# Four group norms of y computed together and applied behind the second projection slab, with the samples' state updates spread over more slabs

## The chip, the cores and the metric

The kernel runs on one core of a Trainium2 chip. The metric is the device time of one launch in microseconds, as the median of several runs. The core has five engines that run side by side and meet at semaphores: PE (matrix multiplications into eight PSUM banks), DVE (elementwise and reductions), ACT (functions of one input, copies out of PSUM), POOL (here it mostly issues DMAs) and SP (issues the weight loads). PEld is PE's weight load, which overlaps its multiplications.

## The reference

One layer of a decoder runs for a prompt of 256 tokens and for 8 samples of one token each, with shared weights (width 1024, float32). What matters here is branch B, a Mamba-2 scan whose output y has 2048 channels in 4 groups of 512, and the merge of the two branches:

```python
y = y.reshape(b, l, D_INNER) * jax.nn.silu(z)
yg = y.reshape(b, l, SSM_GROUPS, D_INNER // SSM_GROUPS)
yg = yg * lax.rsqrt(jnp.mean(yg * yg, axis=-1, keepdims=True) + EPS)
y = yg.reshape(b, l, D_INNER) * w['g_ssm']
...
m = sigmoid(ga) * (o_att @ w_pa) + sigmoid(gb) * (y_ssm @ w_pb)
x = x + gt1 * (m @ w_o)
h2 = rms_norm(x) ...          # then a router and 16 experts of width 512
```

For each sample the scan is one step on a state of 32 heads x 64 x 128 (1 MB): the state is decayed, gets x times B added, is written back, and is multiplied with C and summed to the sample's y.

## The kernel before, in words

All activations lie with channels on the 128 partitions and the 264 tokens (256 of the prompt, 8 samples) along the free axis. A slab is 128 output channels: 8 matmuls of 128x128 weights against 128x264 activations, each of which the profile shows as two instructions.

The program builds one list, `jobs` (L246 to L295), and PE, ACT and DVE each walk it in order and do what is theirs in each job. So a job's place in the list is its place in the queue of each of the three engines, and a wait in one job holds up all later jobs of that engine. Jobs with a PSUM result get one of seven banks in rotation (L299 to L306), so PE can start a job only when the job seven places earlier in the rotation has been read out (`start`, L1689). From the expert stage on the banks are named by hand: the gather of the first tokens (L2089) writes banks 5 and 6, and PE waits at L2063 until the last job in each of those two has been read.

The stretch of the change lies between the scan and the second projection:

- `g` 0 to 15: the slabs of the two gates (PE L1794, ACT takes the sigmoid out of PSUM at L1085).
- `ssm` 0 to 7: one sample's state each. ACT spreads x times B into a single buffer (L1079, 16 copies, after the state before has used each half), DVE updates the state (L1471), multiplies it with C (L1475) and sums (L1480). POOL moves the states through three buffers: its list (L842 to L847) is store state b (L844), and for b from 1 to 5 load state b + 2 (L829), for which the store of state b - 1 must have landed. After the last state DVE adds the skip term (L1484), POOL writes y of the samples to memory and reads it back in the other layout (L850, L852).
- `yp` 0 to 3: the norm of one group of 512 channels of the prompt's y. PE sums squares over partitions and channels with a matrix of ones (L2023, two matmuls that give every partition the sum), ACT takes the root (L1087), DVE the reciprocal (L1495) and then scales the group's four blocks of y by gain and factor (L1497).
- `pa` 0 to 7: the slabs of the projection of branch A (PE L2017); DVE multiplies them with the gate out of PSUM (L1513).
- `ys`, `yn`: the same norm for the samples (DVE L1488 to L1490; PE L2026, ACT L1089, DVE L1502 to L1508), once their y has come back from memory.
- `sw`: small matmuls for the router's shift (PE L1965 to L1970). Then `pb` 0 to 7, the slabs of the projection of branch B, 16 matmuls each (PE L2035), the first of which waits for all norms.

Their order before is: ssm 0, g0, yp0, ssm 1, g1, g2, ssm 2, yp1, g3, ssm 3, g4, yp2, ssm 4, g5, g6, ssm 5, yp3, g7, ssm 6, g8, g9, ssm 7, g10 to g15, pa0 to pa6, ys, pa7, yn, sw, pb0 and on.

The weights of these slabs come through six 1 MB slots of a ring, loaded by SP in the order of use; a slot is loaded again when PE has done the last slab that uses it (L630 to L632). The loads of `pb` also wait until all states have landed (L625 to L627), since POOL and SP share the DMA engines.

Of the kernel before, what the change touches and what calls it, by code (L numbers as in the profile page):

```python
# [14 lines left out]
ALU = mybir.AluOpType  # L15
ACT = mybir.ActivationFunctionType
# [3 lines left out]
NP, NS = 256, 8  # L20
T = NP + NS
# [30 lines left out]
def build(nc, t):  # L52
    ctx = ExitStack()
    with ctx:
# [225 lines left out]
            jobs += [("y", a, 6), ("y", a, 7)]  # L280
        jobs += [("fs", i) for i in range(4)]
        merge = [("g", i) for i in range(16)] + [("pa", i) for i in range(8)]
        for g in range(SG):
            merge.insert(1 + 3 * g, ("yp", g))
        for i, j in enumerate(merge):
            if i % 2 == 0 and i // 2 < NS:
                jobs += [("ssm", i // 2)]
            jobs += [j] + ([("ys",)] if j == ("pa", 6) else [])
        jobs += [("yn",), ("sw",)]
        jobs += [("pb", i) for i in range(4)] + [("shr", i) for i in range(4)] + [("pb", i) for i in range(4, 8)]  # L290
        for i in range(8):
            jobs += [("o", i)]
# [218 lines left out]
        def release(eng, ins, j):  # L511

            b, n = bank_of[j]
            ins.then_inc(bank_read[b], 1)
            eng.wait_ge(bank_read[b], n)
# [369 lines left out]
        def _(act):  # L885
# [48 lines left out]
            for j in jobs:  # L934
# [147 lines left out]
                elif k == "g":  # L1082
                    if j[1] == 8:
                        act.wait_ge(o_small, 16 * 9)
                    release(act, fn(gT[:, j[1], :], ps[:, 0:T], ACT.Sigmoid), j)  # L1085
                elif k == "yp":
                    release(act, fn(rs[:, j[1], 0:NP], ps[:, 0:NP], ACT.Sqrt, bias=epsc[:], scale=SG / DI), j)  # L1087
                elif k == "yn":
                    release(act, fn(sm2[:, 32:64], ps[:, 0:32], ACT.Sqrt, bias=epsc[:], scale=SG / DI), j)  # L1089
                elif k == "shr":  # L1090
                    f, n = j[1] % 2, (NS, 1)[j[1] // 2]
                    release(act, fn((shrow, shrow_p)[j[1] // 2][:, 512 * f:512 * f + 512], ps[0:n, :], ACT.Copy), j)
                    act.sem_inc(shdiff_rows, 1)
                    if j[1] == 3:
                        act.dma_start(sh_d, shrow_p).then_inc(rows_out, 16)
                elif k == "o":
                    i = j[1]
                    if i == 0:
                        act.sem_inc(xf_read, 2)
                        act.wait_ge(gsc_ready, 1)  # L1100
                        act.wait_ge(rows_out, 32)
                        act.dma_start(shq, sh_d.rearrange("o (q c) -> (o q) c", c=KD)).then_inc(shq_in, 16)
                    act.wait_ge(x_new, i + 1)
                    fn(hT[:, i, 0:NP], xT[:, i, 0:NP], ACT.Copy, scale=gsc[:, i, NS:NC]).then_inc(xgp_ready, 1)
                    act.wait_ge(xs_new, i + 1)
                    if i >= 4:
                        act.wait_ge(lg_done, (i - 4) // 2 + 1)
                    fn(sqr[:, i % 4, :], xT[:, i, :], ACT.Square).then_inc(sq2_ready, 1)
                elif k == "hx":
                    a, f, (t0, n) = j[1], j[2], TOK[j[1]]  # L1110
                    act.wait_ge(rstd_ready, 2)
                    rows = h2tok[a].rearrange("s (k p) -> s k p", k=KD)[:, :, 64 * f:64 * f + 64]
                    release(act, fn(rows, ps[0:n, :].rearrange("s (p k) -> s k p", k=KD), ACT.Copy, scale=rstd[0:n, a:a + 1]), j)
                    if f == 1:
                        act.dma_start(h2_d[t0:t0 + n, :], h2tok[a]).then_inc(rows_out, 16)
                elif k == "lgt":
                    act.wait_ge(lg_done, 4)
                    fn(lgs, sbank[:, 0:T], ACT.Copy).then_inc(lgs_ready, 1)
                    act.wait_ge(lgt_done, 1)
                    fn(rw[0][:, 0:2], logits[:, 0:2, NE], ACT.Sqrt, bias=epsc[:], scale=1.0 / D)  # L1120
                    fn(rw[0][0:NS, 2:3], logits[0:NS, 2, NE:NE + 1], ACT.Sqrt, bias=epsc[0:NS], scale=1.0 / D).then_inc(sd_ready, 1)
                    act.wait_ge(sd_ready, 1)
                    fn(sdiag, ident[0:NS, 0:NS], ACT.Copy, scale=rw[0][0:NS, 2:3]).then_inc(sdiag_ready, 1)
                elif k == "rk":
                    act.wait_ge(d21_ready, 1)
                    fn(rw[5], rw[4], ACT.Exp).then_inc(rk_exp, 1)
# [69 lines left out]
        def _(dve):  # L1196
# [55 lines left out]
            for j in jobs:  # L1252
# [232 lines left out]
                elif k == "ys":  # L1485
# [3 lines left out]
                    link(v.tensor_tensor(xdt, ys, ys, ALU.mult))  # L1489
                    link(v.tensor_reduce(sm2[:, 0:32].rearrange("p (g b) -> p g b", g=SG),  # L1490
                                         xdt.rearrange("p (g c) b -> p g b c", g=SG), AX.X, ALU.add), y_sq)
                elif k == "yp":
                    g = j[1]
                    read_out(dve, j)
                    link(v.reciprocal(rs[:, g, 0:NP], rs[:, g, 0:NP]))  # L1495
                    for c in range(4 * g, 4 * g + 4):
                        ins = v.scalar_tensor_tensor(yT[:, c, 0:NP], yT[:, c, 0:NP], vec[:, 64 + c:65 + c], rs[:, g, 0:NP],  # L1497
                                                     ALU.mult, ALU.mult)
                    link(ins, y_ready)
                elif k == "yn":  # L1500
                    read_out(dve, j)
                    link(v.reciprocal(sm2[:, 32:64], sm2[:, 32:64]))  # L1502
                    link(v.tensor_tensor(yT[:, :, NP:T], yT[:, :, NP:T],
                                         vec[:, 64:64 + NXB].unsqueeze(2).to_broadcast([128, NXB, NS]), ALU.mult))
                    for g in range(SG):
                        y4 = yT[:, 4 * g:4 * g + 4, NP:T]
                        r4 = sm2[:, 32 + NS * g:40 + NS * g].unsqueeze(1).to_broadcast([128, 4, NS])
                        ins = v.tensor_tensor(y4, y4, r4, ALU.mult)  # L1508
                    link(ins, y_ready)
                elif k == "pa":  # L1510
                    ps, i = filled(dve, j), j[1]
                    read_out(dve, ("g", i))
# [169 lines left out]
        def _(pe):  # L1682
# [38 lines left out]
            for j in jobs:  # L1721
# [287 lines left out]
                elif k == "pa":  # L2009
# [5 lines left out]
                    for c in range(KD):  # L2015
                        w = slot(slots_of(j)[c // 4])[:, c % 4, 128 * (i % 4):128 * (i % 4) + 128]
                        ins = mm(ps[:, 0:T], w, attT[:, c, :],  # L2017
                                 start=c == 0, stop=c == KD - 1)
                elif k == "yp":
                    for q in range(2):  # L2020
                        b = 2 * j[1] + q
                        pe.wait_ge(yp_sq, b + 1)
                        ins = mm(ps[:, 0:NP], onesf[:], u[:, 2 * b, 0:NP], start=q == 0, stop=q == 1)  # L2023
                elif k == "yn":
                    pe.wait_ge(y_sq, 1)
                    ins = mm(ps[:, 0:32], onesf[:], sm2[:, 0:32], start=True, stop=True)  # L2026
                elif k == "pb":
# [2 lines left out]
                        landed(s)  # L2030
                    for c in range(NXB):
                        if i == 0 and c == 0:
                            pe.wait_ge(y_ready, SG + 1)
                        w = slot(("pb", i // 2, c // KD))[:, c % KD, 128 * (i % 2):128 * (i % 2) + 128]
                        ins = mm(ps[:, 0:T], w, yT[:, c, :], start=c == 0, stop=c == NXB - 1)  # L2035
                elif k == "o":
# [231 lines left out]
```

## Time and profile before

| | us |
|---|---|
| median of 3 runs | 774.36 |
| lowest, highest | 774.11, 777.66 |
| the profiled execution, its own time | 773.63 |
| its span, first to last instruction | 772.0 |

| engine | busy us | share of the span |
|---|---|---|
| PE | 730.3 | 95% |
| PEld | 500.8 | 65% |
| DVE | 377.9 | 49% |
| ACT | 291.7 | 38% |
| POOL | 97.8 | 13% |

Times in the trace are counted from the first instruction of the span; 1.6 us of the launch lie outside it. A share of busy time is a mean over stages with different limits, and a matmul's end is modelled, so PE at 95% has less room than it seems in one stage and more in another. The granted clock of PE is 0.997 over the span.

### The profile page before, as it was taken

Reading aid. Unit: us, or ns where it says so; the run is one execution under the profiler, and the core shown is the slowest. Engines: PE = TensorE matmul, PEld = TensorE weight load, DVE = VectorE, ACT = ScalarE, POOL = GpSimd, SP = SyncE. Lnnn points to the kernel's source line nnn. Section 1 sums busy time; section 2 is a strip of 40 time slices with the busy share of each in tenths; the row PEclk is TensorE's granted clock in tenths of the full one; section 3 lists DMA queues with packets and bytes.
Section 4 is the critical chain, followed back from the end, with each engine's and each line's share of the span. In section 5 each row is a group of like instructions: output and inputs, shape, how many; then the busy total and the mean of one; then the engine's idle time right before and its main releaser. Section 6 shows DMA issues by size and latency. Waiting matters only on the chain.

```text
span 772.0 us, 12380 instructions
## 1 busy us (share of the span) xinstructions
PE 730.3 (95%) x4469; PEld 500.8 (65%) x4469; DVE 377.9 (49%) x952; ACT 291.7 (38%) x686; POOL 97.8 (13%) x169
## 2 busy tenths in 40 slices
PE   3899998999999989999989999999999999999986
PEld 3475687778785667888877888887634344434433
DVE  1364337777674087587999311112513244324423
ACT  3221157656775223667876001012522122212202
POOL 4331021122110113430111000000010000000000
PEclk9999999999999999999999999999999999999998
DMA  9997374979785621349999797467999999999991
GB/s 313 330 346 226 115 205 153 327 234 321 243 296 176 216 60 60 117 124 367 378 292 336 257 345 272 146 265 294 338 420 422 415 423 422 417 421 421 418 383 60
DMA packets 88649, 219.47 MB, mean 284 GB/s; under 512 B 11990, under 2 KB 55598, under 8 KB 75145
## 3 DMA queue, kind: packets, MB, share of 16 engines
q1 hardware_dynamic: 73360, 181.71, 64.3%
q0 software_dynamic: 7840, 31.67, 12.1%
q10 hardware_dynamic: 7384, 5.25, 2.2%
q8 instruction: 38, 0.62, 0.3%
q14 instruction: 27, 0.21, 0.1%
HBM read 207.07 MB, written 13.22 MB: 285 GB/s over the span
## 4 chain that ended last, share of the span: by engine, by line
PE 70%; DMA 8%; DVE 7%; ACT 6%; issue 4%; SPq 1%; ACTq 1%; POOLq 1%; POOL 0%; DVEq 0%
PE bank L1794 16%; PE bank L2127 13%; PE bank L2035 7%; PE bank L2152 6%; PE bank L2043 4%; PE bank L1704 4%; PE bank L1787 3%; PE bank L2017 3%; DMA conv_out<-in_w_mod 3%; DMA arena<-in_w_up 3%; PE bank L2181 2%; PE bank L1744 2%; DMA arena<-in_state_ssm 2%; DVE arena L1471 1%; ACT arena L1079 1%
## 5 line engine op out<-in xcount | busy, mean ns | idle before, releaser
L1794 PE MATMUL bank<-h_normed,weight_ring 128*128 128x264 f32 x1024 | 237.4, 388 | 2.2 <-ACT conv_work L1087 2.2
L1794 PEld LDWEIGHTS bank<-h_normed,weight_ring 128*128 128x128 f32 x1024 | 191.2, 190 | 37.3 <-issue 4.2
L2127 PE MATMUL bank<-arena,h_normed 128*64 128x512 f32 x136 | 60.3, 594 | 0.0
L2035 PE MATMUL bank<-y_T,weight_ring 128*128 128x264 f32 x256 | 57.4, 386 | 0.4 <-DVE y_T L1508 0.4
L2035 PEld LDWEIGHTS bank<-y_T,weight_ring 128*128 128x128 f32 x256 | 48.5, 190 | 8.7 <-issue 0.5
L1592 DVE TENSOR_TENSOR arena<-arena,bank 128x512 f32<-128x512 f32 x8 | 8.4, 1052 | 85.6 <-PE bank L2127 85.6
L1704 PE MATMUL bank<-identity,arena 128*128 128x128 f32 (+5 forms) x218 | 30.6, 281 | 13.4 <-ACT arena L903 9.5
L1079 ACT ACTIVATE arena<-conv_out,early_small 128x128 f32<-128x128 f32 x128 | 38.3, 387 | 11.3 <-DVE arena L1471 10.2
L2152 PE MATMUL bank<-arena 128*64 128x512 f32 x88 | 39.2, 595 | 0.0
L1395 DVE SCALAR_TENSOR_TENSOR conv_work<-conv_work,conv_out 128x288 f32<-128x288 f32 x72 | 37.8, 525 | 2.5
L872 POOL DMA_INDIRECT h_normed<-h_scratch,token_rows x7 | 7.1, 1018 | 248.7 <-DVE token_rows L1559 135.1
L2127 PE MATMUL bank<-conv_out,h_normed 128*64 128x512 f32 x76 | 34.7, 594 | 2.6 <-DMA arena<-in_w_up 2.5
L1704 PEld LDWEIGHTS bank<-identity,arena 128*128 128x128 f32 (+5 forms) x218 | 26.1, 149 | 17.1 <-issue 11.2
L1133 ACT ACTIVATE h_normed<-bank,conv_tails 128x128 f32<-128x128 f32 x64 | 17.4, 383 | 51.4 <-PE bank L1704 47.9
L2127 PE MATMUL bank<-weight_ring,h_normed 128*64 128x512 f32 x112 | 31.7, 592 | 0.0
L2017 PE MATMUL bank<-att_T,weight_ring 128*128 128x264 f32 x128 | 28.9, 387 | 1.6 <-ACT arena L1085 1.6
L1787 PE MATMUL bank<-h_normed,weight_ring 128*64 128x264 f32 x256 | 29.8, 388 | 0.0
L2043 PE MATMUL bank<-arena,weight_ring 128*128 128x264 f32 x128 | 29.4, 388 | 0.0
L1517 DVE TENSOR_TENSOR arena<-arena,bank 128x264 f32<-128x264 f32 x8 | 3.4, 430 | 51.9 <-PE bank L2035 51.9
L2127 PEld LDWEIGHTS bank<-arena,h_normed 128*64 128x64 f32 x136 | 18.3, 137 | 16.0 <-issue 16.0
L2017 PEld LDWEIGHTS bank<-att_T,weight_ring 128*128 128x128 f32 x128 | 24.2, 190 | 6.1 <-ACT arena L1085 2.0
L1599 DVE SCALAR_TENSOR_TENSOR x_residual<-bank,conv_out,x_residual 128x256 f32<-128x256 f32 x56 | 26.3, 477 | 3.2 <-PE bank L2181 2.7
(407 smaller groups left out, 1227.8 us busy)
## 6 DMA issues: line engine op xcount, KB each, us to landing
weight_ring<-in_w_in SPq DMA_DIRECT2D x36, 1024.0 KB, 6.2
weight_ring<-in_w_mod SPq DMA_DIRECT2D x22, 1024.0 KB, 9.7
arena<-in_w_down SPq DMA_DIRECT2D x11, 1024.0 KB, 23.8
arena<-in_w_gate SPq DMA_DIRECT2D x10, 1024.0 KB, 14.0
weight_ring<-in_w_down SPq DMA_DIRECT2D x10, 1024.0 KB, 14.7
weight_ring<-in_w_up SPq DMA_DIRECT2D x9, 1024.0 KB, 25.0
arena<-in_state_ssm POOLq DMA_DIRECT2D x8, 1024.0 KB, 11.3
out_ssm_sample<-arena POOLq DMA_DIRECT2D x8, 1024.0 KB, 8.8
```

The source lines that it names most:

```text
L1079: ins = fn(bx[:, NST * c:NST * c + NST], bc[:, b, 0, :], ACT.Copy, scale=xdt[:, c, b:b + 1])
L1133: ins = fn(xg[:, c, :], banks[5 + h][:, 128 * q:128 * q + 128], ACT.Identity, bias=shq[:, c:c + 1])
L1395: link(v.scalar_tensor_tensor(acc, x[:, w:w + XO], vec[:, 104 + 24 * w + i:105 + 24 * w + i], acc, ALU.mult, ALU.add), conv_ready if w == ...
L1599: v.scalar_tensor_tensor(xT[:, c, 0:NP], comb_bank(c)[:, 0:NP], modT[:, 40 + c, NS:NC], xT[:, c, 0:NP], ALU.mult, ALU.add)
L1704: return tr(out, x, ident[0:k, 0:k])
L1787: ins = mm(ps[64 * x:64 * x + 64, 0:T], slot(s)[:, c, o:o + HD], hT[:, c, :], start=c == 0, stop=c == KD - 1, tile_position=(0, 64 * x))
L1794: ins = mm(ps[:, 0:T], w, hT[:, c, :], start=c == 0, stop=c == KD - 1)
L2017: ins = mm(ps[:, 0:T], w, attT[:, c, :], start=c == 0, stop=c == KD - 1)
L2035: ins = mm(ps[:, 0:T], w, yT[:, c, :], start=c == 0, stop=c == NXB - 1)
L2043: ins = mm(ps[:, 0:T], slot(s)[:, c, 128 * (i % 2):128 * (i % 2) + 128], gT[:, c, :], start=c == 0, stop=c == KD - 1)
L2127: ins = mm(banks[i][BLK * e:BLK * e + BLK, :], xg[:, 4 * h + c, BLK * e:BLK * e + BLK], ws[e][c], start=h == 0 and c == 0, stop=h == 1 and ...
L2152: ins = mm(banks[2 + q][BLK * e:BLK * e + BLK, :], aT[:, 2 * h + c, BLK * e:BLK * e + BLK], ws[e][c][:, 512 * q:512 * q + 512], start=h == ...
```

## The change

One job `yp` now stands ahead of g0 and sums the squares of all four groups, each group in a strip of 32 partitions of one bank: 8 matmuls with 32 columns of ones. ACT takes one root and DVE one reciprocal of 128x256. Four jobs `yb` behind pa1 spread each group's factors from one row of its strip to all partitions with a matmul of 32 rows, and DVE scales y with the factors out of PSUM. State b stands ahead of g(2b - 1), so state 7 ahead of g13 where it was ahead of g10. `ys` stands behind pa3 and `yn` behind pa5; the multiplication of the samples' y with the gain moves into `ys`, and the four multiplications with the factors become one. The list has one job with a bank more than before.

The order after the change is: ssm 0, yp, g0, ssm 1, g1, g2, ssm 2, g3, g4, ssm 3, g5, g6, ssm 4, g7, g8, ssm 5, g9, g10, ssm 6, g11, g12, ssm 7, g13 to g15, pa0, pa1, yb0 to yb3, pa2, pa3, ys, pa4, pa5, yn, pa6, pa7, sw, pb0 and on.

```diff
         merge = [("g", i) for i in range(16)] + [("pa", i) for i in range(8)]
-        for g in range(SG):
-            merge.insert(1 + 3 * g, ("yp", g))
-        for i, j in enumerate(merge):
-            if i % 2 == 0 and i // 2 < NS:
-                jobs += [("ssm", i // 2)]
-            jobs += [j] + ([("ys",)] if j == ("pa", 6) else [])
-        jobs += [("yn",), ("sw",)]
+        ahead = {("g", max(2 * b - 1, 0)): [("ssm", b)] for b in range(NS)}
+        ahead[("g", 0)] += [("yp",)]
+        behind = {("pa", 1): [("yb", g) for g in range(SG)], ("pa", 3): [("ys",)], ("pa", 5): [("yn",)]}
+        for j in merge:
+            jobs += ahead.get(j, []) + [j] + behind.get(j, [])
+        jobs += [("sw",)]
...
                 elif k == "yp":
-                    release(act, fn(rs[:, j[1], 0:NP], ps[:, 0:NP], ACT.Sqrt, bias=epsc[:], scale=SG / DI), j)
+                    release(act, fn(rs[:, 0, 0:NP], ps[:, 0:NP], ACT.Sqrt, bias=epsc[:], scale=SG / DI), j)
...
+                    link(v.tensor_tensor(ys, ys, vec[:, 64:64 + NXB].unsqueeze(2).to_broadcast([128, NXB, NS]), ALU.mult))
                 elif k == "yp":
-                    g = j[1]
                     read_out(dve, j)
-                    link(v.reciprocal(rs[:, g, 0:NP], rs[:, g, 0:NP]))
+                    link(v.reciprocal(rs[:, 0, 0:NP], rs[:, 0, 0:NP]), y_ready)
+                elif k == "yb":
+                    ps, g = filled(dve, j), j[1]
                     for c in range(4 * g, 4 * g + 4):
-                        ins = v.scalar_tensor_tensor(yT[:, c, 0:NP], yT[:, c, 0:NP], vec[:, 64 + c:65 + c], rs[:, g, 0:NP],
+                        ins = v.scalar_tensor_tensor(yT[:, c, 0:NP], yT[:, c, 0:NP], vec[:, 64 + c:65 + c], ps[:, 0:NP],
                                                      ALU.mult, ALU.mult)
-                    link(ins, y_ready)
+                    release(dve, ins, j)
                 elif k == "yn":
                     read_out(dve, j)
                     link(v.reciprocal(sm2[:, 32:64], sm2[:, 32:64]))
-                    link(v.tensor_tensor(yT[:, :, NP:T], yT[:, :, NP:T],
-                                         vec[:, 64:64 + NXB].unsqueeze(2).to_broadcast([128, NXB, NS]), ALU.mult))
-                    for g in range(SG):
-                        y4 = yT[:, 4 * g:4 * g + 4, NP:T]
-                        r4 = sm2[:, 32 + NS * g:40 + NS * g].unsqueeze(1).to_broadcast([128, 4, NS])
-                        ins = v.tensor_tensor(y4, y4, r4, ALU.mult)
-                    link(ins, y_ready)
+                    y4 = yT[:, :, NP:T].rearrange("p (g c) b -> p g c b", g=SG)
+                    r4 = sm2[:, 32:64].rearrange("p (g b) -> p g b", g=SG).unsqueeze(2).to_broadcast([128, SG, 4, NS])
+                    link(v.tensor_tensor(y4, y4, r4, ALU.mult), y_ready)
...
                 elif k == "yp":
+                    pe.wait_ge(yp_sq, 2 * SG)
                     for q in range(2):
-                        b = 2 * j[1] + q
-                        pe.wait_ge(yp_sq, b + 1)
-                        ins = mm(ps[:, 0:NP], onesf[:], u[:, 2 * b, 0:NP], start=q == 0, stop=q == 1)
+                        for g in range(SG):
+                            ins = mm(ps[32 * g:32 * g + 32, 0:NP], onesf[:, 0:32], u[:, 4 * g + 2 * q, 0:NP], start=q == 0,
+                                     stop=q == 1, tile_position=(0, 32 * g))
+                elif k == "yb":
+                    pe.wait_ge(y_ready, 1)
+                    r = slice(32 * j[1], 32 * j[1] + 32)
+                    ins = mm(ps[:, 0:NP], ident[r, r.start:r.start + 1].to_broadcast([32, 128]), rs[r, 0, 0:NP], start=True,
+                             stop=True, tile_position=(r.start, 0))
...
                         if i == 0 and c == 0:
-                            pe.wait_ge(y_ready, SG + 1)
+                            for g in range(SG):
+                                read_out(pe, ("yb", g))
+                            pe.wait_ge(y_ready, 2)
```

## Rows read from the trace of the kernel before

**Rows 1.** Busy time by stretch; at the end clock, DMA share, GB/s.

```profile
344.00:438.00 94.00, 90.25 (x444) 77.52 (x441) 80.24 (x91) 62.44 (x164) 12.29 (x22) 1.00 1.03 344
...
556.00:746.00 190.00, 185.25 (x974) 75.43 (x971) 62.85 (x196) 41.45 (x100) 7.12 (x7) 1.00 1.01 418
```

**Rows 2.** The chain that ended last, 340 to 450 us (start, length, what).

```profile
388.62 14.14 DMA arena<-in_state_ssm
```

**Rows 3.** Waits of PE's weight loads, 340 to 452 us.

```profile
PEld bank L1794 <- ACT conv_work L1087: 2.6, 1, 2.6
PEld bank L2017 <- ACT arena L1085: 2.0, 1, 2.0
```

**Rows 4.** Timeline of PE, 338 to 452 us (start, length).

```profile
355.31 1.03 PE L2023 MATMUL bank<-conv_out,ones 128*128 128x256 f32 x4
356.17 7.28 PE L1794 MATMUL bank<-h_normed,weight_ring 128*128 128x264 f32 x32
363.29 1.03 PE L2023 MATMUL bank<-conv_out,ones 128*128 128x256 f32 x4
...
445.07 1.94 PE L1965 MATMUL bank<-conv_out 128*128 128x16 f32 x16
...
448.36 4.02 PE L2035 MATMUL bank<-y_T,weight_ring 128*128 128x264 f32 x17 [0.41 <-DVE y_T L1508]
```

**Rows 5.** Timeline of DVE, the same stretch.

```profile
351.81 0.42 DVE L1463 TENSOR_TENSOR conv_out<-conv_out 128x256 f32<-128x256 f32 x1
...
364.22 1.75 DVE L1495 RECIPROCAL conv_work<-conv_work 128x256 f32<-128x256 f32 x1
366.01 1.67 DVE L1497 SCALAR_TENSOR_TENSOR y_T<-y_T,conv_out,conv_work 128x256 f32<-128x256 f32 x4
367.72 2.48 DVE L1471 SCALAR_TENSOR_TENSOR arena<-arena,sample_decays 128x1024 f32<-128x1024 f32 x2
...
374.76 2.48 DVE L1471 SCALAR_TENSOR_TENSOR arena<-arena,sample_decays 128x1024 f32<-128x1024 f32 x2
...
420.95 2.48 DVE L1471 SCALAR_TENSOR_TENSOR arena<-arena,sample_decays 128x1024 f32<-128x1024 f32 x2 [0.52 <-DVE arena L1480]
...
427.99 0.35 DVE L1484 SCALAR_TENSOR_TENSOR arena<-early_small,sample_decays,arena 128x128 f32<-128x128 f32 x1
...
442.75 0.38 DVE L1490 TENSOR_REDUCE small<-early_small 128x32 f32<-128x128 f32 x1
```

**Rows 6.** Timeline of POOL, the same stretch.

```profile
370.49 0.53 POOL L844 DMA_DIRECT2D out_ssm_sample<-arena  x1 [10.00 <-DVE arena L1471]
...
435.01 1.19 POOL L852 DMA_DIRECT2D y_T<-sy_scratch  x1 [5.83 <-issue]
```

**Rows 7.** By tile, issue to landing: states 3 and 4; 5 to 7.

```profile
DMA to landing us min/median/max: 10.4/10.6/10.8
...
DMA to landing us min/median/max: 12.5/12.7/14.1
```

**Rows 8.** The same for the stores of states 0 to 5.

```profile
DMA to landing us min/median/max: 7.7/8.8/9.7
```

**Rows 9.** The same for the samples' y read back.

```profile
DMA to landing us min/median/max: 5.8/5.8/5.8
```

**Rows 10.** The same for the weights of pa4 to pa7, 398.1 to 404.1 us.

```profile
DMA to landing us min/median/max: 6.6/16.2/19.5
```

**Rows 11.** Timeline of PE, 86 to 96 us, matmuls on a quarter of the array.

```profile
90.29 0.68 PE L1798 MATMUL bank<-conv_out,early_small 128*32 128x264 f32 x8
...
94.66 0.73 PE L1804 MATMUL bank<-conv_work 32*128 32x264 f32 x8
```

**Rows 12.** Timeline of PE and DVE where the expert stage starts.

```profile
546.93 0.94 PE L2093 MATMUL bank<-x_residual 128*128 128x128 f32 x6
...
547.84 0.17 DVE L1549 COPY conv_tails<-bank 128x16 f32<-128x16 f32 x1
...
547.97 3.65 PEld L2099 LDWEIGHTS bank<-conv_states,conv_out 128*128 128x128 f32 x32 [0.30 <-DVE conv_states L1234]
```

## The prediction

> **What bounds the kernel now.** I read the busy time by stretch first. From 344 to 438 us, the gates and the first projection, PE is busy 90.25 of 94 us and the DMA engines are full, share 1.03, at 344 GB/s; from 556 to 746 us, the experts, DMA is full again at 418 GB/s [rows 1]. Both at a granted clock of 1.00, the higher level (2.4 GHz), so the clock has no part in this. In the expert stage the bytes left after the start set the end, and each load there waits for a buffer that PE frees: what comes earlier or later at its start moves the end by about as much. So the change is priced in the stretch up to the first slab of the second projection, pb0, which starts at 448.36 [rows 4].
>
> Second, the waits of PE's weight loads: two stalls there, 2.6 and 2.0 us, both for a bank that ACT had yet to read [rows 3]. Third, the chain of waits: behind ACT stands DVE, and behind DVE the load of one state, 14.14 us from issue to landing [rows 2]. So the stretch has two bounds, PE's own work and the loop of the states (load, update, store, load again into the same buffer), and the change loosens the first more than the second.
>
> **The change part by part.** PE's work first. Two slabs take 363.29 - 356.17 = 7.12 us, one 3.56; a norm 356.17 - 355.31 = 0.86, four 3.44 [rows 4]. Before, slab 0 started one slab ahead of the first norm, at 355.31 - 3.56 = 351.75. Now `yp` stands there and needs the last square, which ends at 352.23 [rows 5]: a new wait of 0.5. `yp` itself is 16 instructions in four strips; eight instructions of that kind took 0.68 [rows 11], so I take 1.2. Above, it is bounded by four strips that take turns, 3.44. `yb` is eight instructions on quarters of the rows, 0.73 in their nearest row [rows 11].
>
> Rows 11 have PE going to a quarter tile and back, and eight instructions still cost about 0.7. The Trainium skill, TensorEngine Tiling (Array Packing), section Tiling Modes, says that a change of the tiling mode drains the engine, which speaks against this change with its two excursions; the rows include that drain, and by them it is small.
>
> Without any wait, slab 0 starts at 352.3 + 1.2 = 353.5, pa0 at 353.5 + 16 x 3.56 = 410.5, pa3 at 410.5 + 3 x 3.56 + 0.73 = 421.9, `yn` at 432.6. Two slabs and 0.2 for `yn` later it is 439.9; `sw` took 448.36 - 0.41 - 445.07 = 2.9 [rows 4], so pb0 starts at 442.8. That is 5.55 earlier than before: 4.6 of stalls and 1.0 of norms. It is the most that the change can give here.
>
> DVE loses little work: one norm cost a reciprocal of 1.75 and a scaling of 1.67 [rows 5]. One reciprocal is left in the states' stretch, so state 1 starts at 364.22 + 1.75 = 366.0 instead of 367.72, and from there states could follow each other every 374.76 - 367.72 = 7.04 [rows 5]: state 7 at 408.2. The four scalings go behind pa1 with a PSUM source, at the same 1.67; there they stand between state 7 and pa2 on DVE, 6.7 in all, and PE next needs a bank of theirs at pa5, some ten microseconds on: cost nothing.
>
> But the states must also be loaded. A store is issued 370.49 - 367.72 = 2.77 after its state starts [rows 5, 6], lands 7.7 to 9.7 later [rows 8], and only then is the load three states on issued. I take 9.7 for the store, since POOL takes a little time between landing and issue; 10.6 for loads 3 and 4; 14.1, the worst row, for load 5, which is again issued among the `pa` weights; 12.7 for 6 and 7 [rows 7]. Then, as starts on DVE:
>
> - state 1: 366.0, store landed 378.5; state 2: 373.0, store landed 385.5.
> - state 3: load issued 369.3, landed 379.9; DVE free 380.1. Starts 380.1, store landed 392.6.
> - state 4: 378.5 + 10.6 = 389.1 (DVE free 387.1), store landed 401.6.
> - state 5: 385.5 + 14.1 = 399.6 (DVE 396.1), store issued 402.4.
> - state 6: 392.6 + 12.7 = 405.3; DVE 406.6 decides.
> - state 7: issued behind state 5's store, 402.9; lands 415.6 (DVE 413.7).
>
> So state 7 starts at 415.6 instead of 420.95 [rows 5]. With 10.4 for every load it would be 411.8, with 14.1 for every one 419.2; 408.2 and 420.95 are the ends.
>
> A load of 1 MB took 10.4 to 14.1 in this stretch and a store 7.7 to 9.7 [rows 7, 8]. The Trainium skill, DMA: Bandwidth & Descriptors, section Anatomy of one DMA, gives 2.0 us plus bytes over 436 GB/s for one DMA of this path, an estimate of 4.4 here; by that the loop would never bind and the first rival would hold. The rows are more than twice it, with the engines full.
>
> What hangs on state 7. Before, from its start to the end of y 427.99 + 0.35 - 420.95 = 7.39 [rows 5]; to the issue of the read back 435.01 - 420.95 = 14.06 [rows 6]; 5.8 to land [rows 9]; three small instructions of `ys`, up to 0.38 each [rows 5], 1.0: 20.9 in all. Before, that was hidden: `yn` stood behind pa7. Now `yn` is two slabs earlier in PE's queue, and pa6, pa7 and `sw` are queued behind it. So pb0 starts no sooner than 20.9 + 0.2 + 7.12 + 2.9 = 31.1 after state 7: 415.6 + 31.1 = 446.7. It is 1.65 earlier than before, and 3.9 later than PE alone would allow. On the way PE also waits at pa3, for the bank of pa0, which DVE reads half a microsecond after y (423.5 against 421.9); that lies inside the same bound. DVE sits in `ys` meanwhile; pa4 and pa5 are queued behind it, and their banks are wanted only by pb1 and later. The root and reciprocal of `yn` lie beside pa6 and pa7.
>
> The weights of pa4 to pa7 landed by 404.1 + 19.5 = 423.6 [rows 10]. With DMA full, earlier states push them later, perhaps by 2; PE asks for them at 427.1 and waits anyway until 429.4 without loss. SP's wait for all states ahead of the `pb` loads ends five microseconds sooner; those loads had and have slack.
>
> Last, the bank. One job more turns the rotation by one, so the job of the ranks, the last one of all, moves from bank 4 to bank 5, and PE waits for bank 5 before the three filler matmuls at L2093. Before, these ran at 546.93 while DVE was still choosing, and the gather followed at 547.97; now they start when DVE has copied the ranks' counts, 547.84 + 0.17 = 548.01, and the gather behind them. Six instructions took 0.94 in all [rows 12], some 0.3 of it the tail of the last, an estimate: 0.7 later. The cover is gone; below, the loss is nothing, if the loads at the start of the experts hide it.
>
> Sum: -1.65 + 0.7 = -0.95 against the profiled execution's 773.63, so 772.7. The median stands 0.7 above that execution: 773.4.
>
> **The rivals.** First, **the states keep DVE's pace**: with DVE released sooner the loads are issued sooner and meet fewer weights, and state 7 starts by 412.6 or earlier. For it: loads 3 and 4 needed only 10.6 [rows 7], and PE's stalls go for certain. Against: the loop took 14.1 on the chain [rows 2], and DMA has no idle share. pb0 at 442.8, less the 0.7 of the gather: 4.85 faster, a median of 769.5, or 768.8 if the gather costs nothing.
>
> Second, on the other side, **the samples' norm stalls PE**: `yn` two slabs earlier, ahead of pa6, while state 7 comes hardly sooner. It decides from 448.36 - 31.1 - 0.7 = 416.5 on: state 7 later than that makes the kernel slower. For it: the DMA engines are full, so 5 us of states earlier means as much of other traffic in their way. With 14.1 for every load, state 7 at 419.2, it is +2.6, a median of 777.0; with state 7 where it was, 420.95, +4.4 and 778.8.
>
> Third, the four strips of `yp` take turns and cost 3.44: PE comes 2.2 later, but `yn` still waits, so the time stays at the forecast; only the first rival would shrink, to 2.6 faster.
>
> **How the numbers follow.** Forecast, state 7 between 412.6 and 418.5 and the gather at 0 to 0.7: 0.64. First rival 0.20, second beyond 418.5 0.16 (the third is inside the forecast). A measurement of this kernel can tell about 0.5%, 3.9 us, from no change. Faster by that needs 4.6 at pb0, state 7 by 412.6: the first rival, less a little for its weaker half, 0.17. Slower by that needs state 7 at 420.4 or later, most of the second rival: 0.12. Within: 0.71. Range: the ends 768.8 and 778.8 leave out next to nothing; with a tenth left out on each side, 769.6 to 777.6.
>
> **What would show it.** Right: no wait of PE's weight loads on ACT among the gates; state 7's update near 415; a wait of PE at `yn` of some 2 us and one at pa3; pb0 near 446.7; the fillers at L2093 behind DVE's copy at L1549. Wrong: state 7 by 412 with no wait at `yn`, or after 417; a wait of pa4 for its weights of more than 2 us; a `yp` of over 2 us; or a difference in the expert stage that the 0.7 doesn't explain.

## The result and the profile after

The changed kernel takes 778.31 us in the median of 22 runs (774.17 to 781.10), the kernel before 773.85 on the same chip (22 runs, 771.64 to 779.24): a ratio of 1.0051, 95% interval 1.0038 to 1.0064. That is slower by 0.5%, and outside the range of the prediction. The profiled execution took 780.34 us (span 778.7) at a mean granted clock of 0.988; the one before had 773.63, 772.0 and 0.997. Line numbers shift by a few lines; the jobs are named beside them.

This execution reaches the stretch 1.1 us earlier than the one before: its last square is at 350.72, where [rows 5] have 351.81. To compare a time of after with one of before, add 1.1.

First, busy time by stretch; the last three columns are the granted clock, the DMA share and GB/s.

```profile
344.00:436.00 92.00, 88.33 (x435) 74.90 (x434) 73.44 (x85) 50.49 (x154) 12.29 (x22) 0.98 1.02 342
436.00:440.00 4.00, 1.18 (x6) 0.73 (x5) 1.33 (x5) 0.00 (x0) 0.00 (x0) 0.88 0.70 162
440.00:444.00 4.00, 4.00 (x11) 3.17 (x11) 1.41 (x4) 1.57 (x2) 0.00 (x0) 0.50 0.01 4
...
553.00:558.00 5.00, 5.00 (x25) 5.00 (x25) 2.21 (x11) 1.02 (x2) 0.00 (x0) 0.50 0.94 337
```

PE is idle for most of 436 to 440, and right behind that the clock is 0.50, the lower of its two levels (1.2 GHz), while PE is busy all the time. The same shows from 553 to 558, in the gather. In the profiled execution before, the clock stayed at the higher level from 17 to 768 us, these places among them. A busy column alone hides this: it says 4.00 of 4.00, for 11 instructions, where 4 us at the higher level hold some 18 (32 take 7.28 us, below).

Second, the waits of PE's weight loads between 340 and 455 us.

```profile
PEld bank L2014 <- DVE arena L1510: 3.6, 1, 3.6
PEld bank L2029 <- issue: 3.2, 1, 3.2
```

The two waits on ACT of [rows 3] are gone; in their place stand one of `pa` (L2014) for a bank of DVE's and one of `yn` (L2029). Third, PE's timeline, the answer to [rows 4].

```profile
351.29 1.07 PE L2020 MATMUL bank<-conv_out,ones 128*32 128x256 f32 x16 [0.46 <-DVE conv_out L1462]
...
352.29 57.23 PE L1791 MATMUL bank<-h_normed,weight_ring 128*128 128x264 f32 x256
409.36 7.28 PE L2014 MATMUL bank<-att_T,weight_ring 128*128 128x264 f32 x32
416.57 0.71 PE L2025 MATMUL bank<-conv_work,identity 32*128 32x256 f32 x8
...
424.24 12.63 PE L2014 MATMUL bank<-att_T,weight_ring 128*128 128x264 f32 x48 [3.20 <-DVE arena L1510]
439.70 0.61 PE L2029 MATMUL bank<-small,ones 128*128 128x32 f32 x2 [2.82 <-DVE small L1489]
440.12 10.22 PE L2014 MATMUL bank<-att_T,weight_ring 128*128 128x264 f32 x32
...
452.90 2.27 PE L2040 MATMUL bank<-y_T,weight_ring 128*128 128x264 f32 x9
```

All 16 gates run in one go (57.23 us). `yp` costs 1.07 and `yb` 0.71. Then PE waits 3.20 at pa3 and 2.82 at `yn`, and pa6 and pa7 take 10.22 where pa0 and pa1 took 7.28. pb0 starts at 452.90, 454.0 on the scale of before: 5.6 later than its 448.36 instead of earlier.

Fourth, DVE's timeline: the last square, four starts of states, the end of y and the first instruction of `ys`.

```profile
350.72 0.42 DVE L1462 TENSOR_TENSOR conv_out<-conv_out 128x256 f32<-128x256 f32 x1
...
366.33 2.48 DVE L1470 SCALAR_TENSOR_TENSOR arena<-arena,sample_decays 128x1024 f32<-128x1024 f32 x2
...
389.04 2.48 DVE L1470 SCALAR_TENSOR_TENSOR arena<-arena,sample_decays 128x1024 f32<-128x1024 f32 x2 [1.05 <-issue]
...
406.95 2.48 DVE L1470 SCALAR_TENSOR_TENSOR arena<-arena,sample_decays 128x1024 f32<-128x1024 f32 x2 [2.00 <-issue]
...
416.33 2.48 DVE L1470 SCALAR_TENSOR_TENSOR arena<-arena,sample_decays 128x1024 f32<-128x1024 f32 x2 [2.37 <-issue]
...
423.37 0.35 DVE L1483 SCALAR_TENSOR_TENSOR arena<-early_small,sample_decays,arena 128x128 f32<-128x128 f32 x1
...
438.54 0.29 DVE L1487 TENSOR_TENSOR y_T<-y_T,z_samples 128x128 f32<-128x128 f32 x1 [6.18 <-DMA y_T<-sy_scratch]
```

State 7 starts at 416.33 (417.4 on the scale of before), 3.5 earlier than in [rows 5] and 1.8 later than predicted. Fifth, issue to landing by tile, three answers: the last two parts of the weights of pa0 to pa3 (256 KB each, issued at 385.4 and 386.1), the load of state 7, and the samples' y (the store 4.7, the read back 8.6, where [rows 9] have 5.8).

```profile
DMA to landing us min/median/max: 18.4/20.5/22.5
...
DMA to landing us min/median/max: 14.6/14.6/14.6
...
DMA to landing us min/median/max: 4.7/6.7/8.6
```

In the kernel before, the last of these weight parts was issued at 390.55 and took 13.4; now it is issued 4.5 us sooner and lands at 408.6, 4.6 us later than the 404.0 of before. PE wanted it at 409.1: it was in time by half a microsecond, in this run. Last, PE and DVE in the gather, the answer to [rows 12].

```profile
551.24 0.32 PE L2061 MATMUL bank<-assigned_bf,ones_bf 128*128 128x16 bf16 x3
552.61 1.65 PE L2098 MATMUL bank<-x_residual 128*128 128x128 f32 x6 [1.05 <-DVE conv_tails L1546]
554.05 5.88 PE L2104 MATMUL bank<-conv_states,conv_out 128*128 128x128 f32 x32
...
561.84 0.35 PE L2076 MATMUL bank<-conv_tails,conv_states 128*128 128x50 bf16 x3
```

The three fillers (L2098, six instructions) wait 1.05 for DVE's copy and take 1.65 instead of 0.94, and the gather behind them 5.88 where it took 3.84. From the first instruction of the ranks (550.90) to the token numbers (561.84) are 10.9 us; before, 7.4 (546.35 to 553.72). So in this execution 4.5 are lost up to pb0 (5.6 against the last square) and 3.6 in the gather; the experts give 1.4 of these 8.1 back, and the span is 6.7 longer.

### The profile page after: what moved, and what is told of

The parts are those of the page before. It is cut to its first block, busy times and chain, and to the rows that moved or that the text cites. A ratio compares the mean times of both kernels' runs of the same rounds, so it can differ in the third digit from the quotient of the medians.

```text
span 778.7 us, 12380 instructions
## 1 busy us (share of the span) xinstructions
PE 735.8 (94%) x4477; PEld 504.7 (65%) x4477; DVE 371.5 (48%) x946; ACT 280.8 (36%) x676; POOL 97.8 (13%) x169
## 4 chain that ended last, share of the span: by engine, by line
PE 69%; DMA 13%; ACT 6%; issue 5%; DVE 5%; SPq 1%; ACTq 1%; POOLq 1%; POOL 0%; DVEq 0%
PE bank L1791 16%; PE bank L2132 13%; PE bank L2040 7%; PE bank L2157 6%; DMA arena<-in_state_ssm 4%; PE bank L2048 4%; PE bank L1701 4%; PE bank L1784 3%; DMA conv_out<-in_w_mod 3%; DMA arena<-in_w_up 3%; PE bank L2186 2%; PE bank L1741 2%; PE bank L2014 1%; PE bank L1942 1%; DVE arena L1470 1%
## 5 line engine op out<-in xcount | busy, mean ns | idle before, releaser
L1701 PE MATMUL bank<-identity,arena 128*128 128x128 f32 (+5 forms) x218 | 30.1, 278 | 13.6 <-ACT arena L902 9.3
L2014 PE MATMUL bank<-att_T,weight_ring 128*128 128x264 f32 x128 | 34.0, 431 | 3.2 <-DVE arena L1510 3.2
L2014 PEld LDWEIGHTS bank<-att_T,weight_ring 128*128 128x128 f32 x128 | 27.2, 215 | 9.3 <-DVE arena L1510 3.6
L1596 DVE SCALAR_TENSOR_TENSOR x_residual<-bank,conv_out,x_residual 128x256 f32<-128x256 f32 x56 | 26.2, 476 | 3.6 <-PE bank L2186 3.0
```

What stands on the lines that cost most here:

```text
L1596: v.scalar_tensor_tensor(xT[:, c, 0:NP], comb_bank(c)[:, 0:NP], modT[:, 40 + c, NS:NC], xT[:, c, 0:NP], ALU.mult, ALU.add)
L1701: return tr(out, x, ident[0:k, 0:k])
L2014: ins = mm(ps[:, 0:T], w, attT[:, c, :], start=c == 0, stop=c == KD - 1)
```

## The experiments

Three causes stood open: the bank of the ranks, the place of `yn` in PE's queue, and the DMA engines in the stretch of the states. Apart from E2 the versions build on the changed kernel. For each, the kernel before ran on the same chip, with medians of 772.88, 773.24, 773.09 and 772.79 us in the four sets (E1 to E4, E5 to E8, E9 and E10, E11).

**E1: the ranks out of PE's way.** The ranks' job and a job of the expert stage exchange banks 5 and 2, so that the ranks lie in neither of the two banks for which the gather waits, as before.

```diff
+            b = {("hx", 1, 1): 5, ("rk",): 2}.get(j, b)
```

> The changed kernel with one thing undone: the ranks' bank. hx(1,1) takes bank 5 and the ranks bank 2, so PE need not wait for DVE's copy of the counts ahead of the three filler matmuls. Theory (the lost fillers cost a wait of 1 us and then the clock, 3.6 us from the ranks to the first token numbers): the fillers start right behind the ranks' matmuls, no half clock at 551 us, ranks to token numbers back from 10.6 to about 7.0 us, time 1.5 to 3.5 us below the changed kernel's 778.3, so 775 to 777. Rival (the bank costs its 0.7 us and no more, the clock fell there for another reason): 777.6, half clock still there.

Measured: 775.06 us, ratio 1.0028 (1.0010 to 1.0047), 0.0023 or 1.8 us below the changed kernel, whose interval overlaps this one. Ranks to token numbers took 547.20 to 554.57, 7.4 us, as before. The rest of the loss stays. Its profiled execution also has something new, seen here on PE's timeline:

```profile
413.47 9.04 PE L2015 MATMUL bank<-att_T,weight_ring 128*128 128x264 f32 x32 [3.00 <-issue]
```

PE waits 3.0 us at pa0, at the weights: the last part of them was issued at 387.05 and landed at 413.27, 26.2 us later. pa0 and pa1 then take 9.04 instead of 7.28.

**E2: the same wait put into the kernel before.**

```diff
+            b = {("hx", 0, 1): 4, ("rk",): 6}.get(j, b)
```

> The kernel before with that one thing done: hx(0,1) and the ranks exchange banks 4 and 6, so PE waits for DVE's copy of the counts ahead of the fillers. Theory: fillers 1 us late, half clock in the gather, ranks to token numbers 10.6 instead of 7.0 us, time 1.5 to 3.5 us above the kernel before, 775.5 to 777.5. Rival (0.7 us and no more): 774.5.

Measured: 775.80, ratio 1.0041 (1.0021 to 1.0060), with no other edit. Here is PE in its profiled execution.

```profile
549.36 0.91 PE L2094 MATMUL bank<-x_residual 128*128 128x128 f32 x6 [1.10 <-issue]
...
555.75 0.35 PE L2072 MATMUL bank<-conv_tails,conv_states 128*128 128x50 bf16 x3
```

The fillers wait 1.10 and the way from ranks (547.61) to token numbers is 8.1, 0.77 longer: the prediction's 0.7. But the median lost 2.9 us. This profiled execution is the fastest of its 12, at a clock of 0.996; three of them run at 0.988 to 0.990 and take 778.3 to 779.0. So the wait itself costs 0.7 to 0.8. That the clock takes the rest, in part of the runs, is likely from the changed kernel's profile (gather 5.88), but no trace of E2 shows it, and one of the later versions (E6) has the clock at half in the gather with its fillers in time.

**E3: `yn` back behind pa7**, on top of E1.

```diff
-        behind = {("pa", 1): [("yb", g) for g in range(SG)], ("pa", 3): [("ys",)], ("pa", 5): [("yn",)]}
+        behind = {("pa", 1): [("yb", g) for g in range(SG)], ("pa", 3): [("ys",)], ("pa", 7): [("yn",)]}
```

> As e1, and the samples' norm on PE back behind pa7 (only yn moved; ys stays behind pa3). Theory (PE's wait at yn and the half clock after it cost 2.8 + 2.9 us): no wait at yn, pa6 and pa7 at full clock, pb0 near 447.5 instead of 452.9, time 3 to 5 us below e1, about the kernel before, 772.5 to 774.5. Rival (the second projection is held by something else, such as its weights or DVE's scalings): pb0 stays past 450, time within 1 us of e1.

Measured: 771.65, ratio 0.9975 (0.9954 to 0.9997), 0.0053 or 4.1 us below E1, and the two intervals do not overlap. The place of `yn` is the largest single loss of the change. But the gain left is 1.9 us, and not the 5.5 of PE's stalls and norms. PE in its profiled execution:

```profile
414.73 10.31 PE L2015 MATMUL bank<-att_T,weight_ring 128*128 128x264 f32 x32 [2.96 <-issue]
```

And the last two weight parts of pa0 to pa3, from issue to landing:

```profile
DMA to landing us min/median/max: 16.5/21.5/26.5
```

Wait and half clock at pa0 again: 3.0 of waiting, and 10.31 - 7.28 = 3.0 of clock (granted at 0.50 from 416 to 420 us). They account for the whole miss: pb0 is at 450.03, on the scale of before 448.9 (its last square is 1.16 later), 6.1 above the 442.8 of PE's own work. The fastest of its runs, 767.8 and 767.9 us, are those with the highest mean clock, 0.999 and 0.998.

**E4: all three norms late** (`yb` behind pa4, `ys` behind pa6, `yn` behind pa7), on top of E1.

> As e3, and yb behind pa4 instead of pa1, ys behind pa6. Theory (the wait at pa3 comes from four banks of yb between pa0 and pa3 while DVE still updates state 7; with yb later the bank of pa0 is wanted by yb2 only): no wait at pa3, no half clock before pb0, pb0 at 443 to 444, time 769 to 771, 3 to 4.5 us below the kernel before. Rival (DVE's scalings, now ending only a slab or two ahead of pb0, or the samples' y take the place of the wait): pb0 past 446, time 772 or more.

Measured: 772.68, ratio 0.9995 (0.9973 to 1.0016). The expected gain did not come: the scalings were not what held PE. The wait at pa0 is there again (2.61, the last weight part took 25.8), and nothing that stands behind pa0 can take it away.

**E5: E3 with 14 filler matmuls ahead of pa0's wait for its weights.**

```diff
+                    for _ in range(14 if i == 0 else 0):
+                        mm(ps[:, 0:128], ident[:], onesf[:], start=True, stop=True)
                     for s in slots_of(j):
                         landed(s)
```

> e3 with 14 filler matmuls of 128 columns (about 3 us of PE) ahead of PE's wait for the weights of pa0; their result is overwritten. Theory (the weights of pa0 land some 3 us after PE wants them, and the wait also halves the clock, which makes the two slabs behind it 2 to 3 us longer): no half clock between 410 and 425 us, pa0 starts when it did, pa0 to pa1 in 7.1 to 7.5 us instead of 10.3, time 1.5 to 3 us below e3's 771.65, so 768.5 to 770. Rival (the weights are late in few runs and the profiled one was such a run): the fillers cost their 3 us and the time rises to 773 to 774.5.

Measured: 771.50, ratio 0.9987 (0.9960 to 1.0014). PE's timeline:

```profile
410.19 3.29 PE L2010 MATMUL bank<-ones,identity 128*128 128x128 f32 x28
413.32 7.29 PE L2017 MATMUL bank<-att_T,weight_ring 128*128 128x264 f32 x32
```

The fillers do keep the clock: pa0 and pa1 take 7.29, and no record at the lower level is left until the last microseconds of the kernel. pb0 comes at 445.59 (445.8 on the scale of before), 3.0 above PE's own work, which is the fillers. The median gains nothing over E3, short of the 768.5 to 770 expected. The fillers cost their 3 us whether or not the weights are late: in this very run the last part landed at 411.2, some 1 us after PE would have asked for it.

**E6: E3 with half of each new state stored.** It leaves out the second half of the stored states.

```diff
-                pool.dma_start(so_d[b], sst[b % 3]).then_inc(st_out[b % 3], 16)
+                pool.dma_start(so_d[b][:, 0:1024], sst[b % 3][:, 0:1024]).then_inc(st_out[b % 3], 16)
```

> e3 with only the first half of each sample's new state stored to memory (the second half of that output is left out), 4 MB less for the DMA engines. Theory (the DMA engines are full in this stretch, so the faster loop of the states and the weights of the projection take from each other): last transfer of the weights of pa0 to pa3 lands by 406, no wait at pa0, state 7 starts 3 us or more earlier, pb0 3 to 6 us earlier, time 767 to 769. Rival (the DMA engines had room, the weights are late because SP issues them late): weights and state 7 within 1 us of e3, time 771 to 772.5.

Measured: 768.81, ratio 0.9948 (0.9929 to 0.9966). The last three weight parts, from issue to landing:

```profile
DMA to landing us min/median/max: 11.6/13.7/18.0
```

And PE's timeline:

```profile
409.80 7.28 PE L2015 MATMUL bank<-att_T,weight_ring 128*128 128x264 f32 x32
...
442.07 14.29 PE L2041 MATMUL bank<-y_T,weight_ring 128*128 128x264 f32 x63
```

With 4 MB less to move, the weights land at 405.0, PE waits for nothing, and pb0 starts at 442.07; its last square is 0.64 earlier than before's, so that is 442.7 against the 442.8 of the prediction's sum without waits. The gain that PE's stalls promised exists, and the DMA engines withhold it.

**E7: E3 with each state where the list before had it** (ahead of g0, g1, g3, g4, g5, g7, g8, g10).

> e3 with the states where the kernel before had them (state 7 ahead of g10 and so on): of the change only the norms are left. Theory (the loop of the states is set by DVE and the DMA engines, and the norms' work on DVE was what held it back; the place of the states in the list matters little): states start within 1 us of e3's, a wait of PE on ACT among the gates of at most 1 us, the weights of pa0 as late as in e3, time 770.5 to 773. Rival (it was the place of the states that made ACT late): PE waits 3 us or more on ACT among g10 to pa1, and the time goes to 774 or more.

Measured: 773.09, ratio 0.9990 (0.9968 to 1.0012), not to be told from E3. No wait on ACT among the gates returned, state 7 started at 415.56, and pa0 waited 2.4. So it was the single early norm that freed the gates and sped the states up; the new places of the states in the list do nothing that can be measured.

**E8: E4 with the 14 fillers.**

> e4 with the same 14 fillers ahead of pa0. Theory: as for e5, 1.5 to 3 us below e4's 772.68, so 769.5 to 771. Rival: 774 or more.

Measured: 772.33, ratio 0.9985 (0.9967 to 1.0002), no gain over E4: as with E5, the clock stays and the fillers cost what it saves.

**E9: work instead of fillers.** E1 with `sw` ahead of pa0, and `yb`, `ys`, `yn` behind pa4, pa5, pa6.

```diff
+        behind = {("pa", 4): [("yb", g) for g in range(SG)], ("pa", 5): [("ys",)], ("pa", 6): [("yn",)]}
+        ahead[("pa", 0)] = [("sw",)]
...
-        jobs += [("sw",)]
```

> The changed kernel with the ranks' job and another job of the expert stage exchanging banks (so PE has no bank to wait for ahead of the fillers of the gather, as in the kernel before), the small matmuls of the router's shift (sw, 2.9 us) ahead of pa0 instead of ahead of pb0, yb behind pa4, ys behind pa5, yn behind pa6. Theory: what PE loses at pa0 is a wait for the last part of the weights of pa0 to pa3, which the faster states push to 411 to 415 us; 2.9 us of work that has to be done anyway take the place of that wait, so it costs nothing, the granted clock stays at its higher level, yn waits little, and pb0 starts some 3 us earlier than with yn behind pa7 alone: 768 to 770 us, a ratio of 0.993 to 0.996. Rival 1: the small matmuls keep the granted clock no better than a wait, and it halves behind them: 771.5 to 774. Rival 2: the samples' y is read back only by 438 to 440 us, so PE waits at yn, one slab earlier than in the other versions, as much as it saved at pa0: 771 to 773.

Measured: 770.37 us (12 runs, 768.06 to 772.90), ratio 0.9962 (0.9945 to 0.9979), a little above the range expected. PE's timeline:

```profile
411.49 1.85 PE L1963 MATMUL bank<-conv_out 128*128 128x16 f32 x16
...
414.46 18.04 PE L2015 MATMUL bank<-att_T,weight_ring 128*128 128x264 f32 x80 [0.17 <-issue]
...
441.62 0.38 PE L2030 MATMUL bank<-small,ones 128*128 128x32 f32 x2 [1.16 <-DVE small L1490]
```

The weights landed as late as ever (the last part took 26.3), but `sw` stands where the wait was, what is left of it is 0.17, and the clock stays at 1.00 through the stretch. pb0 starts at 445.58, 444.5 on the scale of before. `yn` still waits 1.16. The read back of y took 8.0 and landed at 437.9, but DVE came to `ys` only at 440.45: the scalings of `yb`, 6.73 from 433.23 on, now stand right ahead of it in DVE's queue. So this wait is for DVE's own work and not for the transfer, and the expectation had left that out. All 12 runs have a mean clock of 0.994 to 0.998. This version is faster than both kernels; against E3, whose interval overlaps, it is steadier (its slowest run 772.9, there 774.9).

**E10: E1 with 14 fillers ahead of the wait of `yn`**, which stays behind pa5.

> The changed kernel with the banks of the gather exchanged as before, yn behind pa5 as in the change, and 14 filler matmuls of 128x128 (about 3 us) ahead of PE's wait at yn. The version without fillers gave a ratio of 1.0028, the one with yn behind pa7 0.9975. Theory A: what yn costs two slabs early is mostly the clock that halves behind the wait; with fillers the wait is kept but the clock stays, pa6 and pa7 take 7.2 us, and the ratio falls to about 0.998 to 1.000. Theory B: it is the wait itself, and the fillers only add to it where y is back in time: 1.002 to 1.006.

Measured: 776.81, ratio 1.0043 (1.0028 to 1.0059). Theory A's forecast failed and B's held: the fillers do not repay an early `yn`. Its one trace can't say what `yn` costs without them. There PE had already waited 4.89 at pa0, the next two slabs took 9.04, and when PE came to `yn`, at 439.77, y had been back since 435.6, so the fillers simply cost 3 us.

**E11: E4 with the states held to their old pace** (ahead of g0, g5, g7, g10, g12, g14, pa1, pa3).

> The changed kernel with the banks of the gather exchanged as before, yb behind pa4, ys behind pa6, yn behind pa7 (the version of these places alone gave a ratio of 0.9995), and the states ahead of g0, g5, g7, g10, g12, g14, pa1 and pa3, so that they keep about the pace that they had in the kernel before (state 3 near 388, state 7 near 420 us) while the gates run without stalls. Theory A (order): what held pa0 was that the states' loads and stores, issued sooner, took the DMA engines from the weights of pa0 to pa3; with the states back at their old pace the last part of these weights lands by 409 us, PE does not wait at pa0, and pb0 starts near 444 us, then held by the samples' y: 768.5 to 770, a ratio of 0.994 to 0.996. Theory B (bytes): the DMA engines are full all the way, and PE, which asks for these weights 4 to 5 us sooner, gets them no sooner whatever the states do: they land at 411 or later, PE waits at pa0 again, and the ratio stays at 0.998 to 1.001.

Measured: 782.81, ratio 1.0117 (1.0091 to 1.0143). The last two weight parts of pa0 to pa3, from issue to landing:

```profile
DMA to landing us min/median/max: 13.6/13.6/13.6
```

PE's timeline:

```profile
410.06 14.40 PE L2016 MATMUL bank<-att_T,weight_ring 128*128 128x264 f32 x64
...
450.42 0.61 PE L2031 MATMUL bank<-small,ones 128*128 128x32 f32 x2 [9.57 <-DVE small L1491]
```

Busy time of one stretch, the granted clock third from the end:

```profile
444.00:460.00 16.00, 9.58 (x48) 8.51 (x49) 3.12 (x12) 0.29 (x1) 0.00 (x0) 0.50 0.88 294
```

On the order of the transfers theory A held: with states 3 to 5 later, the weights land by 400.4, in 13.6 us as before, though PE asks for them as early as in E3; PE doesn't wait at pa0. Its time failed. I had placed the states too late: state 1 started at 374.15, since ACT spreads it only behind g4's sigmoid, and state 7 at 425.55, not near 420. `yn` waits 9.57, the clock falls, and pb0 starts at 455.55. What the weights won, the samples' y lost several times over, since it hangs on state 7.

## Why the prediction was wrong, point by point

**PE's own work: right.** `yp` 1.07 (1.2 taken), `yb` 0.71 (0.73), wait for the last square 0.46 (0.5), both waits on ACT gone, pb0 at 442.7 without other waits (442.8), by E6. The third rival (strips that take turns, 3.44) is out. The Trainium skill, TensorEngine Tiling (Array Packing), section Tiling Modes, says that a change of the tiling mode drains the engine. Here the whole excursion of `yb` cost PE 0.73, any drain included: pa2 starts 7.85 after pa0, where two slabs take 7.12.

**State 7: a size off.** 417.4 for 415.6. The load of state 7 took 14.6 where the sum took 12.7; the loads before it took 11.3, 10.3, 13.1 and 12.6 for 10.6, 10.6, 14.1 and 12.7. That is beyond the 416.5 from which the second rival decides, and past the 417 that the prediction named as a sign of being wrong.

**From state 7 to pb0: the step "31.1 after state 7" was mis-sized.** It was 452.90 - 416.33 = 36.6. The read back took 8.6 instead of 5.8, though it was issued 0.6 sooner after state 7 (13.5 for 14.06). And pa6 and pa7 took 2.9 more, because PE had waited at `yn` and its clock had halved. (The wait at pa3 cost some 1.7 in the same way, 12.63 for three slabs that take 10.95 in E8. That lay inside the wait for y, and by 432 the clock was back at 1.00.) With 1.8 for state 7, these 2.2 and 2.9 make 6.9 of the 7.3 by which pb0 missed its forecast (454.0 for 446.7). Rows 9 hold a single transfer; over the versions it took 3.6 to 8.7, so one row was no bound.

**"The clock has no part in this" was wrong.** It was read from a kernel in which PE's waits of this stretch, 2.20 and 1.56 us, left the clock at 1.00, and the change puts longer ones in. In each profile where PE waited 2.4 to 4.9 us in this stretch, the slabs behind the wait took 1.5 to 3.0 us more than at the higher level (the least in E4: 19.50 for five slabs that took 18.04 in E9). The Trainium skill, TensorE: Matmul & The Clock Gate, section What's actually happening, says that the lower level is the default and that activity releases it. The traces agree: 0.50 behind the waits of the change and of E3, and with fillers or `sw` in their place 1.00 (E5, E8, E9). Falls of the clock without such a wait stand in the last section.

**The weights of pa0 to pa3 were not asked about.** The prediction put the delay on pa4 to pa7, "perhaps by 2", as hidden. They were (a wait of 1.0 at pa4 in E11 is the most seen); the earlier four weren't: they are loaded while states 3 to 5 come sooner, took 22 to 28 us instead of 13.4, and held PE for up to 4.9 (E10). In the profiled execution of the change they landed half a microsecond ahead of PE, so its trace alone would not have told. "DMA full, share 1.03" was read as a bound on the states; it bounded PE just as much, and PE, freed of its stalls, ran into it. The Trainium skill, DMA: Bandwidth & Descriptors, section Queues, rings and completion order, says that each DMA engine takes turns between its queues, a packet at a time. E6 and E11 agree in that the weights came in time when the states' queue asked for less or later; whether the packets' sizes set the shares was not tried.

**The gather: mechanism and wait right (0.7), the clock missed.** E2 measures the wait as 0.77 and the whole as 2.9; E1 takes it out for 1.8. By the two the bank costs about 2 to 3 us, and of E1 and E2 only E2 is clear of noise.

**The sum.** Each version is measured against the same kernel before, so the steps add up to the whole by construction: bank +1.8 (E1 against the change), place of `yn` +4.1 (E3 against E1), all the rest of the change -1.9 (E3). The forecast had +0.7 for the bank and -1.65 for all the others. The second rival had the right mechanism and, with 777.0 to 778.8, about the right time, but for a state 7 later than 418.5; at 417.4 it was the read back and the clock that took the place of the state, so that its time was met is in part luck.

Not settled: why E1's profiled execution, one of its four fastest, shows no wait at `yn`, while its median lies 4.1 above E3's. What `yn` costs is shown by the medians; that it is the wait and the clock behind it is shown in the trace of the change alone. The traces do show that the waits can stand in for each other. In the change PE lost nothing at pa0, was done with pa5 at 436.9, and y came at 438.5. In E1 PE lost 3.0 and 1.8 at pa0 and came to `yn` at 437.4, and there the read back took 4.1 and y had been back since 433. Which of the two E1's slower runs have is open.

## What to carry to other kernels

Where the DMA engines are full, taking stalls off one engine can move the wait to a transfer, as it did here: before counting the gain, ask for each load in the stretch when its reader will want it and what is issued sooner beside it. Price a new wait of PE of a few microseconds with the slower clock behind it, and rather put work that has to be done anyway there than fillers. A longer list turns the rotation of buffers for all later jobs, so look up what the last job of the list lands on.

## What the runs showed of the hardware

- The granted clock also fell without a long wait right ahead: behind the small matmuls of `sw` in E1 (0.57 from 448 to 452 us, ahead of it 1.00), and in E6's gather (0.66 from 541 to 546), with fillers in time. E4, E7 and E10 show the same fall behind `sw` (0.58 to 0.70 in four microseconds). Ahead of pb0 in the kernel before, E3, E5, E6 and E8, and ahead of pa0 in E9, the same matmuls left the clock at 1.00; what decides is open.
- The last part of the weights of pa0 to pa3, 256 KB, took 13.4 to 28.4 us from issue to landing, with the DMA share at 1.01 to 1.05 either way: the share tells that the engines are full, not whose transfer they serve.
- The read back of 64 KB took 3.6 us (E3) to 8.7 us (E11) from one version to the next.
- Sixteen matmul instructions in four strips of 32 columns took 1.07 us together, about what four of full width take (1.03); the four strips ran side by side.
